# A two-block decoder kernel: queries and keys projected by tokens and turned by TensorE, and ScalarE making half of the convolution products of GpSimd's tiles

### What is the reference?

```python
h = rms_norm(x, norm_g); mem_h = rms_norm(mem, mem_norm_g)
c_glu, c_gate, d_q, d_k, d_v, d_gate, x_q, x_gate, merge = split(h @ w_in)
a, b = split(c_glu)                       # convolution branch
u = depthwise_conv31(a * sigmoid(b), conv_dw) + conv_dw_b
y_conv = (silu(layer_norm(u)) * silu(c_gate)) @ w_conv_proj
q, k = rms_norm(heads(d_q)), rms_norm(heads(d_k))   # 16 heads of 64, each normed by itself
y_diff = (rms_norm((softmax1 - lam * softmax2) @ v) * silu(d_gate)) @ w_diff_proj
xq, xk = rms_norm(heads(x_q)), rms_norm(heads(mem_h @ w_mem_kv, keys))  # 4 heads of 256
y_mem = (softmax(xq @ xk.T) @ xv * silu(x_gate)) @ w_x_proj
x = x + (sigmoid(merge) * [y_conv, y_diff, y_mem]).sum() @ w_out
```

### Which lines change?

All eight query and key slots of the first block become token-major. ScalarE copies such a slot out by tokens and squares it; for the heads of 64 VectorE sums each head's squares by a reduction, for the heads of 256 ScalarE sums while it squares. ScalarE takes logarithm and exponential of the sums, 16 or 4 columns; VectorE scales all heads with one instruction; TensorE turns the tile with eight transposes (`head_turn`), and ScalarE copies it out with the gain. The norm of `mem` is taken after ub0, not in slot q0.

GpSimd gets tiles 2 to 7, whole, in three pairs. In each pair ScalarE makes the products of the first tile (2, 4, 6) and GpSimd those of the second (3, 5, 7); GpSimd makes all additions. ScalarE has seven places for its products and makes two behind each weight piece of the attention slots, three behind each of dg0, dg1, xg0. VectorE keeps tiles 0 and 1.

```diff
-POOL_TILES = (3, 4, 5, 6, 7)
-SHARED_TILE, POOL_TAPS = 7, 16
+POOL_TILES = (2, 3, 4, 5, 6, 7)
...
-        add_slots("x", (f"q{i}", "w_in", COL_Q + i * SLOT), (f"k{i}", "w_in", COL_K + i * SLOT))
-        add_slots("x", (f"v{i}", "w_in", COL_V + i * SLOT), token_major=True)
-    add_slots("x", *((f"xq{i}", "w_in", COL_XQ + i * SLOT) for i in range(2)))
-    add_slots("mem", *((f"xk{i}", "w_mem_kv", i * SLOT) for i in range(2)))
+        add_slots("x", (f"q{i}", "w_in", COL_Q + i * SLOT), (f"k{i}", "w_in", COL_K + i * SLOT),
+                  (f"v{i}", "w_in", COL_V + i * SLOT), token_major=True)
+    add_slots("x", *((f"xq{i}", "w_in", COL_XQ + i * SLOT) for i in range(2)),
+              token_major=True)
+    add_slots("mem", *((f"xk{i}", "w_mem_kv", i * SLOT) for i in range(2)),
+              token_major=True)
...
-        conv_places = [big[3][:, i * T:(i + 1) * T] for i in range(2)]
+        conv_places = [big[3][:, i * T:(i + 1) * T] for i in range(KT)]
+        act_products = [(t, k) for t in POOL_TILES[::2] for k in range(1, CONV_K)]
+        act_place = {use: 1 + i % (KT - 1) for i, use in enumerate(act_products)}
...
+            def head_turn(name):
+                src, unit = tm_half(HEAD_NORMS[name][0]), units.take(name + " turn")
+                for wait in W(("scaled heads", name), units.free(name + " turn")):
+                    e.wait_ge(*wait)
+                for j in range(4):
+                    for t in range(TT):
+                        to = j * T + t * P
+                        m = e.transpose(unit[:, to:to + P], src[:, t, j * P:(j + 1) * P],
+                                        ident[:, :])
+                m.then_inc(*mark("turned heads", name))
...
-                if pending in HEAD_NORMS:
+                if pending in BY_TOKENS:
+                    head_turn(pending)
+                elif pending in HEAD_NORMS:
...
-            def ahead(s, between=()):
+            products_left = list(act_products)
+            def conv_products(n):
+                for _ in range(min(n, len(products_left))):
+                    t, k = products_left.pop(0)
+                    i = act_products.index((t, k))
+                    before_it = act_products[i - (KT - 1)] if i >= KT - 1 else None
+                    for wait in W(("u", t // 4), ("gains", None), ("in_lo", "x", KT - 1),
+                                  ("tap", *before_it) if before_it else None):
+                        e.wait_ge(*wait)
+                    e.activation(conv_places[act_place[t, k]], conv_in[:, t, k:k + T], ACT.Copy,
+                                 scale=v("conv_dw", t * CONV_K + k)).then_inc(
+                        *mark("act product", (t, k)))
+            def ahead(s, between=(), products=0):
                 hi(s.pieces[0] + 2)
+                conv_products(products)
                 for f in between:
                     f()
                 hi(s.pieces[1] + 2)
+                conv_products(products)
...
+            def head_copy_by_tokens(name):
+                dst = tm_half(HEAD_NORMS[name][0])
+                for wait in W(("slot", name)):
+                    e.wait_ge(*wait)
+                e.copy(dst, tm(units.ap(name))).then_inc(
+                    *mark("copied", name, ("unit free", name)))
+                dim = HEAD_NORMS[name][3]
+                before_it = BY_TOKENS.index(name) - 1
+                for wait in W(("copied", name), work.free(name),
+                              ("scaled heads", BY_TOKENS[before_it]) if before_it >= 0 else None):
+                    e.wait_ge(*wait)
+                if dim == DIFF_HEAD_DIM:
+                    e.activation(work.ap(name)[:, :], flat(HEAD_NORMS[name][0]),
+                                 ACT.Square).then_inc(*mark("sq", name))
+                    return
+                head_rms = rms_of_heads[:, 0:2 * TT]
+                for t in range(TT):
+                    for h in range(SLOT // dim):
+                        c = slice(h * dim, (h + 1) * dim)
+                        i = 2 * t + h
+                        a = e.activation(work.ap(name)[:, i * dim:(i + 1) * dim], dst[:, t, c],
+                                         ACT.Square, accum_out=head_rms[:, i:i + 1])
+                a.then_inc(*mark("sq", name, ("work free", name)))
+            def head_roots_by_tokens(name):
+                table(LN_EXP)
+                dim = HEAD_NORMS[name][3]
+                head_rms = rms_of_heads[:, 0:4 * T // dim]
+                for wait in W(("head squares" if dim == DIFF_HEAD_DIM else "sq", name)):
+                    e.wait_ge(*wait)
+                e.activation(head_rms, head_rms, ACT.Ln, bias=EPS6,
+                             scale=1.0 / HEAD_NORMS[name][3]).then_inc(*mark("ln", name))
+                for wait in W(("ln", name)):
+                    e.wait_ge(*wait)
+                e.activation(head_rms, head_rms, ACT.Exp, scale=-0.5).then_inc(
+                    *mark("root", name))
+            def head_gains(name):
+                dst, gain, per_head, _ = HEAD_NORMS[name]
+                unit = tiles4(units.ap(name + " turn")[:, :])
+                for wait in W(("turned heads", name), ("gains", None)):
+                    e.wait_ge(*wait)
+                for j in range(per_head):
+                    a = e.activation(dst[:, j:4:per_head, :], unit[:, j:4:per_head, :], ACT.Copy,
+                                     scale=gain[:, j:j + 1])
+                a.then_inc(*mark("gained", name, ("normed", name),
+                                ("unit free", name + " turn")))
...
-                ahead(s, between=exps)
-                if n == 0:
-                    inverse_rms("mem", mem_tm, lambda half: ("loaded", "mem"))
-                    scale_tokens("mem", mem_tm, mem_tm)
-                if name in HEAD_NORMS:
+                if pending in BY_TOKENS:
+                    exps.insert(0, partial(head_roots_by_tokens, pending))
+                ahead(s, between=exps, products=2)
+                if name in BY_TOKENS:
+                    head_copy_by_tokens(name)
+                elif name in HEAD_NORMS:
...
-                if pending in HEAD_NORMS:
+                if pending in BY_TOKENS:
+                    head_gains(pending)
+                elif pending in HEAD_NORMS:
...
-                ahead(slot[name])
+                ahead(slot[name], products=3)
                 half_tanh(name)
-            ahead(slot["xg0"])
+            ahead(slot["xg0"], products=3)
...
-            def ahead(s, between=(), convolve=3, taps=taps):
+            def ahead(s, between=(), convolve=0):
                 for part in range(PIECES):
                     lo(s.pieces[part] + 2)
-                    convolve_some(convolve, taps)
+                    convolve_some(convolve)
...
+            def head_squares_by_tokens(name):
+                dim = HEAD_NORMS[name][3]
+                if dim == DIFF_HEAD_DIM:
+                    for wait in W(("sq", name)):
+                        e.wait_ge(*wait)
+                    e.tensor_reduce(rms_of_heads[:, 0:4 * T // dim],
+                                    work.ap(name)[:, :].rearrange("p (i c) -> p i c", c=dim),
+                                    AX, ALU.add).then_inc(
+                        *mark("head squares", name, ("work free", name)))
+            def head_scale_by_tokens(name):
+                dim = HEAD_NORMS[name][3]
+                head_rms = rms_of_heads[:, 0:4 * T // dim]
+                dst = flat(HEAD_NORMS[name][0]).rearrange("p (i c) -> p i c", c=dim)
+                for wait in W(("root", name)):
+                    e.wait_ge(*wait)
+                e.tensor_tensor(dst, dst, head_rms.unsqueeze(2).to_broadcast(
+                    [P, 4 * T // dim, dim]), ALU.mult).then_inc(*mark("scaled heads", name))
...
-                ahead(s, between=norms, convolve=3 if n < 4 else 2 if n < 16 else 4)
-                if n == 0:
-                    inverse_rms("mem", mem_tm, lambda half: ("loaded", "mem"))
-                    scale_tokens("mem", mem_tm, mem_tm)
-                if pending in HEAD_NORMS:
+                if pending in BY_TOKENS:
+                    head_squares_by_tokens(pending)
+                    norms.insert(0, partial(head_scale_by_tokens, pending))
+                ahead(s, between=norms, convolve=2)
+                if pending in BY_TOKENS:
+                    pass
+                elif pending in HEAD_NORMS:
...
-            ahead(slot["dg1"], convolve=4, taps=shared_taps)
+            ahead(slot["dg1"])
             gate_slot("dg1", half_of(q_cm, 1), ("normed", "dn1"))
-            ahead(slot["xg0"], convolve=4, taps=shared_taps)
+            ahead(slot["xg0"])
...
-            def convolve(tiles):
-                for k in range(POOL_TAPS if tiles[0] == SHARED_TILE else CONV_K):
-                    for t, product in zip(tiles, conv_places):
-                        dst, src = conv_acc[:, t, :], conv_in[:, t, k:k + T]
```

(42 more changed lines are left out.)

19 lines of the change are left out of this document (14 added, 5 removed).

### Where does the old version spend its time?

How to read it: one execution, slowest core, us unless ns; L and a number is a source line. 1 busy time by engine, 2 the same in 40 slices (tenths; PEclk the granted TensorE clock), 3 DMA queues, 4 the chain that set the end, 5 groups by cost and what they waited for, 6 DMA issues and landing times.

```text
span 1257.0 us, 14295 instructions
## 1 busy us (share of the span) xinstructions
PE 1107.7 (88%) x5044; PEld 745.9 (59%) x5044; DVE 971.3 (77%) x1964; ACT 564.0 (45%) x1036; POOL 574.8 (46%) x554
## 2 busy tenths in 40 slices
PE   6999999999999998999588987888878897787777
PEld 6989898888989888977344532444324442232222
DVE  5489999967799866787898678886788867787755
ACT  5476768764446434696323333233332333222311
POOL 0099999999800000000444544544544444344432
PEclk9999999999999999999899999999999999999999
DMA  6544343443455554435799999999999999999996
GB/s 249 209 156 160 132 145 135 151 150 139 163 201 188 214 172 170 170 104 223 307 425 428 427 427 427 427 426 427 427 426 427 427 427 426 426 424 427 423 427 270
DMA packets 53944, 374.28 MB, mean 298 GB/s; under 512 B 6896, under 2 KB 6896, under 8 KB 9200
## 3 DMA queue, kind: packets, MB, share of 16 engines
q0 software_dynamic: 37152, 268.45, 50.7%
q1 hardware_dynamic: 14512, 100.67, 22.0%
q10 hardware_dynamic: 2208, 4.24, 1.0%
HBM read 372.29 MB, written 1.05 MB: 297 GB/s over the span
## 4 chain that ended last, share of the span: by engine, by line
PE 28%; DMA 24%; POOL 22%; DVE 19%; issue 3%; ACT 3%; ACTq 0%; POOLq 0%; DVEq 0%; SPq 0%
DMA big<-in_experts,big 11%; POOL conv_acc L2314 11%; POOL big L2310 10%; PE unit L760 9%; PE unit L443 5%; PE unit L445 5%; PE unit L444 5%; DMA conv_in<-in_experts,big 5%; DMA work_two<-in_experts,big 4%; DMA row<-in_experts,big 4%; DVE row L1959 3%; DVE w_lo L1505 2%; DVE big L1959 2%; DVE big L1865 2%; DVE big L1862 2%
## 5 line engine op out<-in xcount | busy, mean ns | idle before, releaser
L1229 ACT ACTIVATE probs<-ident,big 128x128 f32<-128x128 f32 x255 | 102.5, 402 | 430.2 <-DVE big L1969 430.2
L443 PE MATMUL unit<-in_hi,w_hi 128*128 128x256 f32 x800 | 263.3, 329 | 4.1 <-DVE w_lo L1505 4.0
L760 PE MATMUL unit<-row,probs 128*128 128x512 f32 x448 | 213.9, 607 | 47.4 <-ACT probs L1229 47.2
L1505 DVE TENSOR_TENSOR w_lo<-w_raw,w_hi 128x2048 fp32r<-128x2048 f32 x89 | 205.5, 2316 | 56.7 <-ACT w_hi L885 56.7
L444 PE MATMUL unit<-in_lo,w_hi 128*128 128x256 f32 x800 | 227.2, 284 | 0.0
L445 PE MATMUL unit<-in_hi,w_lo 128*128 128x256 f32 x800 | 227.1, 284 | 0.0
L885 ACT CAST w_hi<-w_raw 128x2048 fp32r<-128x2048 f32 x89 | 169.1, 1905 | 106.5 <-DMA w_raw<-in_weights 60.6
L760 PE MATMUL unit<-big,probs 128*128 128x512 f32 x344 | 166.7, 613 | 40.9 <-ACT probs L1229 40.8
L2333 POOL DMA_INDIRECT row<-in_experts,big x112 | 133.9, 1196 | 132.1 <-PE unit L760 116.4
L760 PEld LDWEIGHTS unit<-row,probs 128*128 128x128 f32 x448 | 77.8, 190 | 157.7 <-ACT probs L1229 99.5
L443 PEld LDWEIGHTS unit<-in_hi,w_hi 128*128 128x128 f32 x800 | 154.4, 193 | 26.7 <-issue 20.9
(11 more groups left out here) (313 smaller groups left out, 1611.0 us busy)
## 6 DMA issues: line engine op xcount, KB each, us to landing
w_raw<-in_weights SPq DMA_DIRECT2D x90, 1024.0 KB, 4.8
w_waiting<-in_weights SPq DMA_DIRECT2D x2, 1024.0 KB, 8.3
row<-in_experts,big POOLq DMA_INDIRECT x112, 14.8
big<-in_experts,big POOLq DMA_INDIRECT x89, 12.9
big<-in_x SPq DMA_DIRECT2D x2, 512.0 KB, 5.2
big<-in_mem ACTq DMA_DIRECT2D x1, 1024.0 KB, 4.9
big<-in_x ACTq DMA_DIRECT2D x1, 1024.0 KB, 5.0
big<-in_sub_keys_t ACTq DMA_DIRECT2D x1, 1024.0 KB, 6.3
```

Source lines behind the costliest of these rows:

```text
L443: e.matmul(unit[:, to], *hi_hi, start=first, stop=False)
L760: m = e.matmul(unit[:, half * 512:(half + 1) * 512], diag_places[g % 12], UV.ap(g)[:, D + half * 512:D + (half + 1) * 512], start=first, s ...
L1229: e.activation(diag_places[g % 12], ident[:, :], ACT.Copy, scale=here).then_inc(*mark("diag", g))
L1505: e.tensor_tensor(lo_part[:, :, :], raw.ap(p)[:, :, :], hi_part[:, :, :].bitcast(F32), ALU.subtract).then_inc(*mark("lo", p))
```

### How fast was the old version?

| what | value |
|---|---|
| median of 3 runs | 1261.03 us (1259.3 to 1262.95) |
| profiled execution, own time | 1259.03 us |
| its span, first to last instruction | 1257.0 us |
| busy: TensorE, VectorE, ScalarE, GpSimd | 1107.7, 971.3, 564.0, 574.8 us |
| granted TensorE clock, mean | 0.993 of full |

### Faster or slower?

About level: a run takes 0.31% more time than it did.

| | before | after |
|---|---|---|
| median of 8 runs each | 1258.99 us | 1263.34 us |
| profiled execution's span | 1257.0 us | 1261.4 us |
| ratio of the times, 95% interval | | 1.0031 [1.0021, 1.0041] |

The changed kernel is 4.4 us slower, just past the 0.3% that the prediction named as what can be told from no change.

The account below looks back on a forecast made before the run. GpSimd's convolution was taken to bound the kernel up to 342 us, TensorE afterwards. The sum at 308.4 + 52.8 + 0.5, 3.1 us later, turned the profiled 1259.03 us into 1262.1; the median lay 2.0 above, giving 1264, range 1249 to 1274.

Parts of the forecast that it names:

- TensorE is let off 10.3 us before m5 ends: Eight query and key slots: 4.1 us from wider matmuls, 6.2 from transposes replacing sums of squares; m5 ends at 308.4.
- New waits of the norms at nothing: Attention slots: VectorE waits for ScalarE's squares, ScalarE's roots for VectorE's reduction; costed at nothing because both already wait there.
- the slower rival: VectorE holds the attention: slots shrink only 0.5 us each, m5 ends at 314.7, sum at 368.0, time 1270; chance 0.36.
- A step of 2.06 us: GpSimd's convolution: one product and two additions take 2.04 us free, 2.22 with slower hand-overs; 2.06 taken.
- GpSimd at ScalarE's pace, 19 steps left when m5 ends: GpSimd follows ScalarE's products until m5 ends; the 19 steps left cost 39.1 us, with pieces and gates 52.8.
- The stops: VectorE stopping GpSimd after m5: six weight pieces cost 12.0 us and two gates 1.7 us.
- Seven places cost 0.5: ScalarE's seven places for products delay the convolution's sum by 0.5 us, as its product 85 needs step 78 done.
- The sum at 361.7: Start of the convolution's sum: 308.4 + 52.8 = 361.2, plus 0.5; it was 358.56, so 3.1 us later.
- The variance stands 20.8 us behind the sum: TensorE's variance starts 20.8 us after the convolution's sum starts, as before, since the change leaves the steps between alone.
- 878 us from the variance to the end: After the convolution's norm: the time from the variance to the last instruction stays the same 878 us.
- GpSimd is let off nothing: Convolution: GpSimd has 276 instructions for 275 before, and dearer additions in place of products make 11 us more work.
- The faster rival: GpSimd is not held: sum between 345 and 355; at 345.4 TensorE gains 13.1 us, time 1248; chance 0.22.

Follow-up runs that it names:

- products-alone run: Changed kernel with queries, keys and their norms by channels as before, keeping only the new convolution; 1272.49 us, ratio to before 1.0103.
- more-products run: Changed kernel with three ScalarE products instead of two behind each weight piece from slot xv0 on; 1253.47 us, ratio to before 0.9955.

### Why was the prediction right, and where it was not?

1264 was forecast and 1263.34 measured, but two errors cancelled in part: the difference was forecast as 3.1 us and measured as 4.4, from a median that was taken 2.0 us higher than the 1258.99 of the runs beside the changed kernel. That the two lie 0.7 us apart is luck. By its steps:

1. *TensorE is let off 10.3 us before m5 ends.* 10.0 (308.73; forecast 308.4), but made up of two terms that were both off. From 60 us to the end of m5 TensorE's own busy time shrank by 11.7 us, and its idle time grew by 1.8 (before, then after):

```profile
60.00:318.70 258.70, 254.99 (x1537) 223.47 (x1536) 219.49 (x253) 173.28 (x224) 243.82 (x251) 1.00 0.41 147
60.00:308.73 248.73, 243.27 (x1162) 200.06 (x1161) 209.92 (x222) 180.85 (x314) 223.25 (x215) 1.00 0.44 156
```

2. *New waits of the norms at nothing.* Not quite: the idle time was 3.7 us and became 5.5, of which 4.4 (before 2.4) are waits for VectorE's softmax. VectorE has 39.48 of 40 us between 180 and 220 us, fuller than the earlier trace rows, TensorE only 37.72, and the chain stands on VectorE from 108 to 210 us. So the slower rival's mechanism came in small, and the larger saving in step 1 hid it. ScalarE gained 19.4 us (564.0 to 583.4) where gain and loss were to be equal; it stayed hidden.
3. *A step of 2.06 us.* It is 1.94 to 1.98 (355.17 to 357.11, and 19 steps in 37.5 us), 1.6 us less in all. From the product to the first addition it is 0.44 instead of 0.48, from there to the next product 1.50 instead of 1.56.
4. *GpSimd at ScalarE's pace, 19 steps left when m5 ends.* Exactly 19, started at 309.82, 1.1 us behind m5's end because the step before them still ran, and the products-alone run shows it as cause: the end moves with m5 by 9.1 for 9.2 us. Of the 52.8 us, 52.3 came. The stops, 12.0 + 1.7 us forecast, are seven hindered instructions with 13.7 us over their free lengths together (324.69: 1.92 of it).
5. *Seven places cost 0.5.* ScalarE waited three times for a place (7.9 us in all), GpSimd never after 300.7 us. Nothing.
6. *The sum at 361.7.* 360.99.
7. *The variance stands 20.8 us behind the sum, as the change leaves every step between them as it is.* **This is the step that failed.** It was 22.6. The idle time of TensorE was forecast right, 10 to 17 us (14.5 came), but not followed to what it does to the clock. Ten of dp0's matmuls ran at a clock of 0.50, a term that stood in the sum at nothing. Filling the idle time gives the 20.8 back.
8. *878 us from the variance to the end.* 877.8.

"GpSimd is let off nothing" stood in the forecast and holds: 574.8 us busy before, 585.7 after. The faster rival needed GpSimd off ScalarE's pace; the more-products run made that true by hand and gave 1253.47 where the rival had 1248, as its sum came at 351.59 and not at 345.4.

### What carries over to other kernels?

Where a slow engine gets its inputs from a helper, ask at what pace the helper hands them out and by which engine's progress that pace is set: here 10 us less of TensorE's work served only to hand products out earlier, and one more product behind each weight piece from slot xv0 on took 9.9 us off. An idle time that is forecast for TensorE is not finished at its end: read what the granted clock did after such an idle time, and add the slow matmuls. Before moving a wait behind other work, count what that work does to the engine that is waited for.

### What did the runs show of the hardware?

- After 14.5 us of idle time, broken only by the mean, TensorE's first ten matmuls of 512 columns started 0.43 us apart at a granted clock of 0.50, then 0.23 at 1.00. With the idle time filled all of them were at 0.23.
- A tensor_scalar of 2048 elements with one input on VectorE (1.23 us) stopped GpSimd for 0.9 us, a tensor_tensor (2.29 us) for 1.9. I had expected the first to stop nothing.
- A scalar_tensor_tensor tap of VectorE with both tensors in SBUF takes 0.51 us alone and lasts 0.83 to 0.96 beside GpSimd's additions. These are hardly slowed, from 0.74 to 0.79 or 0.81 us each; of the eight additions in 8.33 us above, one lasted 2.66 us, beside a weight piece.
